# Attention weights times values: each product as two, with 64 queries in each half of the array's columns

## The chip, the cores and the metric

The kernel runs on one core of one Trainium2 chip. The metric is the device time of one execution in microseconds. Three runs of the kernel before gave 2975.11, 2975.8 and 2978.62 us, a median of 2975.8 us.

## The reference

The reference is three transformer blocks on 512 tokens of width 1024, in float32. The change touches two of their attentions, both with heads of 64 values.

The second block has a dilated attention with 3 groups of 16 heads. A query sees keys of its own residue class only. After a reordering of tokens, group 0 is a band of 128-key blocks (a block of 128 queries sees its own block and the one before), and in groups 1 and 2 each block of 128 queries sees one block of 128 keys:

```python
lse = jax.nn.logsumexp(scores, axis=-1)
p = jnp.exp(scores - lse[..., None])
out = jnp.einsum('bnrhqk,bnkrhd->bnqrhd', p, vv)
```

The third block has an attention of 8 heads over chosen keys, causal, where block i of 128 queries sees i + 1 blocks of keys:

```python
p = jax.nn.softmax(logits, axis=-1)
return jnp.einsum('bqhk,bqkhd->bqhd', p.astype(vs.dtype), vs)
```

The changed instructions are the last product of each: weights (queries by keys) times values (keys by 64).

## The kernel before, in words

The order of every engine's work is written out by hand, as one Python generator for each engine and stage. Engines meet only at semaphores: `wait_ge` on one, `then_inc` on the other. `together` weaves two generators: each `yield n` of the attention lets the projection of the next pair of heads go n steps ahead. So on TensorE (`self.pe`) the attention of a pair stands in pieces between projection steps of the next pair (`pe_qkv`), and a step is two weight blocks with three matmuls each.

Projections use a split of f32 into two float32r parts: `project` (lines 346 to 353) issues for each block of 128 weights three matmuls over 512 tokens, on the full 128 rows and 128 columns. In a trace the tiles are called `xs_hi`, `xs_lo`, `h_hi`, `slot_hi` and so on. `slot` is the weight stream; `slot_hi` comes from ScalarE (line 318) and `slot_lo` from GpSimd (line 330). All matmuls but the transposes go through the helper `mm`, so their line is 344; the transposes have line 362.

A pair of heads goes these steps in `pe_dilated_attend`: scores of 64 rows (the head dimension) for each of the two heads e, into banks 4 and 5; VectorE adds the distance term and subtracts the maximum; ScalarE takes the exponential into `E`; TensorE transposes `E` into banks 6 and 7; ScalarE copies it into `PT`, keys on partitions and queries on the free axis; TensorE multiplies `PT` as weights with `V` as the moving operand, 65 columns wide: 64 values and a column of ones, which gives the sum of the weights. VectorE copies the result, 128 queries on partitions, into `O` (line 2181). In group 0 this happens for blocks 0 and 1 and then for blocks 2 and 3 (`nt` is 2), in groups 1 and 2 for all four blocks at once. Between the heads of the last round lies a `yield 1`, that is, one projection step; behind the second head follow the transposes of the next pair's values.

`pe_dsa_attend` in the last block does the same for one block of queries i at a time, with 1 to 4 blocks of keys, both heads in one bank (bank 3). VectorE divides by the sums (line 3055) into `o`, which TensorE transposes (line 2981).

Both matmul operands are plain f32 here. For each such call the chip executes two pairs of weight load and matmul, so that a trace holds twice as many as the code has calls.

Elsewhere, in the first block, `product` (lines 366 to 375) issues products of 64 by 64: alternately from partitions 0 to 63 to output partitions 0 to 63, and from 64 to 127 to 64 to 127.

Of the kernel before, what the change touches and what calls it, by code (L numbers as in the profile page):

```python
# [13 lines left out]
P = 128  # L14
# [6 lines left out]
HD = 64  # L21
# [237 lines left out]
class Kernel:  # L259
# [95 lines left out]
    def project_slot(self, out, hi, lo, b0, n, rhs, r0=0, first=True, last=True):  # L355

        return self.project(out, [hi[:, b0 + k, :] for k in range(n)], [lo[:, b0 + k, :] for k in range(n)],
                            [rhs[0][:, r0 + k, :] for k in range(n)], [rhs[1][:, r0 + k, :] for k in range(n)], first, last)

    def transposes(self, bank, src, n=4):  # L360
        for c in range(n):
            ins = self.pe.transpose(bank[:, c * P:(c + 1) * P], src[:, c * P:(c + 1) * P], self.c("ident"))  # L362
        return ins
# [1635 lines left out]
    def pe_dilated_attend(self, g, pair, par):  # L1999
        pe, s, b, u = self.pe, self.s, self.dl, 8 * g + pair  # L2000
        nt, kw = (2, 2 * P) if g == 0 else (4, P)
        q, key = b["q"][:, par, :], b["k"][:, par, :]
        V = b["V"][:, par, :, :].rearrange("p k (a c) -> p k a c", a=2)
        yield 1
        pe.wait_ge(*s["moved"]("g", "q", u))
        pe.wait_ge(*s["copied"]("g", "v", u))
        for first in range(0, TT, nt):
            for e in (0, 1):
                hp, bank = slice(e * HD, e * HD + HD), self.bank[4 + e]
                if first:  # L2010
                    pe.wait_ge(*s["weighed"]("g", u, first - nt, e))
                elif u:
                    pe.wait_ge(*s["weighed"]("g", u - 1, 2 if u <= 8 else 0, e))
                for n in range(nt):
                    i = first + n
                    if g == 0 and i == 0:
                        self.mm(bank[:, 0:P], q[hp, 0:P], key[hp, 0:P])
                        ins = self.mm(bank[:, P:2 * P], q[hp, 0:P], key[hp, 0:P])
                    else:
                        keys = slice((i - 1) * P, (i + 1) * P) if g == 0 else slice(i * P, (i + 1) * P)  # L2020
                        ins = self.mm(bank[:, n * kw:(n + 1) * kw], q[hp, i * P:(i + 1) * P], key[hp, keys])
                ins.then_inc(*s["scored"].mark("g", u, first, e))
            if g == 2 and pair >= 2:
                self.pe_merge(pair - 2)
            yield 3 if g == 0 else 6
            for e in (0, 1):
                pe.wait_ge(*s["exped"]("g", u, first, e))
                self.transposes(self.bank[6 + e], b["E"][:, e, :]).then_inc(*s["turned"].mark("g", u, first, e))
                yield 1 if g == 0 else 2
            for e in (0, 1):  # L2030
                pe.wait_ge(*s["pt_moved"]("g", u, first, e))
                for n in range(nt):
                    i = first + n
                    out = self.bank[4 + e][:, n * (HD + 1):(n + 1) * (HD + 1)]
                    blocks = [(n, i)] if g else [(2 * n, i - 1), (2 * n + 1, i)][i == 0:]
                    for z, (blk, kt) in enumerate(blocks):
                        ins = self.mm(out, b["PT"][:, e, blk * P:(blk + 1) * P], V[:, kt, e, :], z == 0, z == len(blocks) - 1)
                ins.then_inc(*s["mixed"].mark("g", u, first, e))
                if first + nt == TT and e == 0:
                    yield 1  # L2040
        if u == 23:
            self.pe_merge(pair - 1)
            yield 8
            self.pe_merge(pair)
# [892 lines left out]
    def pe_dsa_attend(self, pair, par):  # L2937
        pe, s, b, out = self.pe, self.s, self.ds, self.bank[3]
        q, key = b["q"][:, par, :], b["k"][:, par, :]
        V = b["V"][:, par, :, :].rearrange("p k (a c) -> p k a c", a=2)  # L2940

        def scores(i):
            for e in (0, 1):
                if i:
                    pe.wait_ge(*s["added"]("a", pair, i - 1, e))
                hp = slice(e * HD, e * HD + HD)
                self.mm(self.bank[4 + e][:, 0:(i + 1) * P], q[hp, i * P:(i + 1) * P], key[hp, 0:(i + 1) * P]).then_inc(
                    *s["scored"].mark("a", pair, i, e))

        yield 2  # L2950
        pe.wait_ge(*s["moved"]("a", "q", pair))
        pe.wait_ge(*s["copied"]("a", "v", pair))
        if pair == 0:
            pe.wait_ge(*s["dve_step"]("hm", 2))
            pe.wait_ge(*s["rooted"]("m", 2))
        scores(0)
        yield 2
        if pair == 0:
            self.pe_head_norm(3)
        for i in range(TT):  # L2960
            if i + 1 < TT:
                scores(i + 1)
            for e in (0, 1):
                pe.wait_ge(*s["exped"]("a", pair, i, e))
                self.transposes(self.bank[6 + e], b["E"][:, e, :], i + 1).then_inc(*s["turned"].mark("a", pair, i, e))
            if pair == 0 and i == 0:
                pe.wait_ge(*s["dve_step"]("hm", 3))
                pe.wait_ge(*s["rooted"]("m", 3))
            yield 1
            if i:  # L2970
                pe.wait_ge(*s["moved"]("a", "o", pair, i - 1))
            elif pair:
                pe.wait_ge(*s["moved"]("a", "o", pair - 1, TT - 1))
            pe.wait_ge(*s["pt_moved"]("a", pair, i, 1))
            for e in (0, 1):
                for k in range(i + 1):
                    ins = self.mm(out[:, e * P:e * P + HD + 1], b["PT"][:, e, k * P:(k + 1) * P], V[:, k, e, :], k == 0, k == i)
            ins.then_inc(*s["mixed"].mark("a", pair, i))
            yield 1
            pe.wait_ge(*s["weighed"]("a", pair, i))  # L2980
            pe.transpose(out[:, 2 * P:3 * P], b["o"][:, i % 2, :], self.c("ident")).then_inc(*s["turned"].mark("a", "o", pair, i))
# [357 lines left out]
```

## Time and profile before

| | us |
|---|---|
| median of 3 runs | 2975.8 |
| profiled execution | 2978.92 |
| its span, first to last instruction | 2977.5 |
| TensorE matmuls busy | 2822.0 (95%), 15800 |
| TensorE weight loads busy | 2254.3 (76%), 15800 |
| VectorE busy | 1275.8 (43%) |
| ScalarE busy | 1059.8 (36%) |
| GpSimd busy | 1214.5 (41%) |

The profile is of one execution. PE is TensorE's matmuls, PEld its weight loads, DVE VectorE, ACT ScalarE, POOL GpSimd. Matmuls are pipelined and their recorded ends are modelled, so that durations of neighbours overlap: what a matmul costs in a stream is the distance between starts. The mean granted TensorE clock is 0.981 of full speed.

### The profile page before, as it was taken

What the parts mean: (1) busy time and instruction counts of PE and PEld (TensorE: products, weight loads), DVE (VectorE), ACT (ScalarE), POOL (GpSimd) and SP (SyncE); (2) the same over time, 40 slices, a digit from 0 to 9 for tenths busy, and PEclk for the clock granted to TensorE, in tenths of its full rate; (3) what the DMA queues carried; (4) which work ended last, traced back from release to release, by engine and by line L of the source; (5) the groups of instructions that cost most, each with busy time, mean ns of one, the idle gap of its engine ahead of it and who ended that gap; (6) DMA issues with size and microseconds to landing.
All of it is one profiled execution on the core that took longest, in us unless ns stands there. A gap on an engine that the chain in (4) does not pass through costs nothing.

```text
span 2977.5 us, 37721 instructions
## 1 busy us (share of the span) xinstructions
PE 2822.0 (95%) x15800; PEld 2254.3 (76%) x15800; DVE 1275.8 (43%) x2058; ACT 1059.8 (36%) x1613; POOL 1214.5 (41%) x1012
## 2 busy tenths in 40 slices
PE   7999979989989999899989999999989999999998
PEld 5888856669868888688868888888755756788886
DVE  3322054474453220546224442344525887466621
ACT  4222244532342222333233333233435334444422
POOL 5444543230154445445433333334444312455553
PEclk9999999999999999999989999999999999999999
DMA  3222211110012223222212122232221211222232
GB/s 141 99 99 83 93 65 58 66 58 18 25 62 99 99 87 96 86 99 96 101 51 71 64 74 84 85 93 78 90 85 57 68 43 50 71 87 99 94 96 78
DMA packets 39770, 234.57 MB, mean 79 GB/s; under 512 B 4264, under 2 KB 4520, under 8 KB 19120
## 3 DMA queue, kind: packets, MB, share of 16 engines
q1 hardware_dynamic: 37104, 224.66, 22.2%
q10 hardware_dynamic: 2496, 7.50, 0.9%
q8 instruction: 125, 2.05, 0.3%
q14 instruction: 45, 0.37, 0.0%
HBM read 227.86 MB, written 4.28 MB: 78 GB/s over the span
## 4 chain that ended last, share of the span: by engine, by line
PE 85%; DVE 9%; ACT 3%; POOL 2%; issue 1%; DMA 0%; SPq 0%; ACTq 0%; DVEq 0%; POOLq 0%
PE bank L344 83%; PE bank L362 2%; POOL slot_lo L330 1%; DVE h_lo L572 1%; DVE x L586 1%; ACT slot_hi L318 1%; DVE y L584 1%; POOL acc L1966 1%; DVE S L3025 1%; DVE S L3030 1%; DVE st L3032 0%; DMA slot<-in_wstream 0%; ACT L519 0%; DVE qk L2527 0%; ACT e L993 0%
## 5 line engine op out<-in xcount | busy, mean ns | idle before, releaser
L330 POOL TENSOR_TENSOR slot_lo<-slot,slot_hi 128x512 fp32r<-128x512 f32 (+2 forms) x964 | 1150.3, 1225 | 1684.4 <-ACT slot_hi L318 1684.4
L344 PE MATMUL bank<-h_hi,slot_hi 128*128 128x512 f32 (+1 forms) x1544 | 628.4, 407 | 69.0 <-DVE h_lo L572 40.8
L318 ACT CAST slot_hi<-slot 128x1024 fp32r<-128x1024 f32 (+2 forms) x482 | 426.3, 933 | 539.5 <-PE bank L344 532.7
L344 PE MATMUL bank<-h_hi,slot_lo 128*128 128x512 f32 (+1 forms) x1544 | 610.5, 395 | 0.0
L344 PE MATMUL bank<-h_lo,slot_hi 128*128 128x512 f32 (+1 forms) x1544 | 610.4, 395 | 0.0
L344 PEld LDWEIGHTS bank<-h_hi,slot_hi 128*128 128x128 f32 (+1 forms) x1544 | 293.2, 190 | 166.3 <-issue 62.3
L344 PE MATMUL bank<-xs_hi,slot_hi 128*128 128x512 f32 x896 | 365.6, 408 | 14.5 <-DVE xs_lo L572 14.4
L344 PE MATMUL bank<-xs_hi,slot_lo 128*128 128x512 f32 x896 | 351.3, 392 | 0.0
L344 PE MATMUL bank<-xs_lo,slot_hi 128*128 128x512 f32 x896 | 350.6, 391 | 0.0
L344 PEld LDWEIGHTS bank<-h_hi,slot_lo 128*128 128x128 f32 (+1 forms) x1544 | 293.6, 190 | 65.4 <-issue 0.9
L344 PEld LDWEIGHTS bank<-h_lo,slot_hi 128*128 128x128 f32 (+1 forms) x1544 | 293.6, 190 | 60.8 <-issue 3.5
L344 PE MATMUL bank<-act_hi,slot_hi 128*128 128x512 f32 x656 | 256.5, 391 | 0.1
L344 PE MATMUL bank<-act_hi,slot_lo 128*128 128x512 f32 x656 | 255.2, 389 | 0.0
L344 PE MATMUL bank<-act_lo,slot_hi 128*128 128x512 f32 x656 | 255.2, 389 | 0.0
L344 PEld LDWEIGHTS bank<-xs_hi,slot_hi 128*128 128x128 f32 x896 | 169.2, 189 | 55.4 <-issue 17.5
L344 PEld LDWEIGHTS bank<-xs_hi,slot_lo 128*128 128x128 f32 x896 | 169.0, 189 | 37.4
L344 PEld LDWEIGHTS bank<-xs_lo,slot_hi 128*128 128x128 f32 x896 | 169.7, 189 | 30.2
L344 PEld LDWEIGHTS bank<-act_hi,slot_hi 128*128 128x128 f32 x656 | 123.1, 188 | 26.4 <-issue 1.2
L344 PEld LDWEIGHTS bank<-act_lo,slot_hi 128*128 128x128 f32 x656 | 123.1, 188 | 26.2 <-issue 0.7
L344 PEld LDWEIGHTS bank<-act_hi,slot_lo 128*128 128x128 f32 x656 | 123.1, 188 | 25.8
L2101 ACT ACTIVATE E<-S 128x512 f32<-128x512 f32 x64 | 40.5, 632 | 195.9 <-DVE S L2170 195.9
L2181 DVE COPY O<-bank 128x130 f32<-128x130 f32 (+1 forms) x64 | 23.1, 362 | 192.1 <-PE bank L344 192.1
(428 smaller groups left out, 3406.2 us busy)
## 6 DMA issues: line engine op xcount, KB each, us to landing
slot<-in_wstream SPq DMA_DIRECT2D x159, 1024.0 KB, 4.9
slot<-in_wstream SPq DMA_DIRECT2D x48, 704.0 KB, 4.2
slot<-in_wstream SPq DMA_DIRECT2D x33, 512.0 KB, 3.7
group_natural<-O ACTq DMA_DIRECT2D x1, 2112.0 KB, 13.1
O<-group_natural ACTq DMA_DIRECT2D x4, 528.0 KB, 10.6
x<-in_x SPq DMA_DIRECT2D x2, 1024.0 KB, 10.2
skew<-bias_by_distance ACTq DMA_DIRECT2D x1, 2048.0 KB, 10.8
out_x<-x SPq DMA_DIRECT2D x2, 1024.0 KB, 4.4
```

Of the source, the lines that this page charges most:

```text
L318: act.copy(self.slot_hi[n % 2][:, half], self.slot[n % 2][:, half]).then_inc(*self.s["slot_hi"].mark(n, k))
L330: ins = pool.tensor_tensor(self.slot_lo[n % 2][:, piece], self.slot[n % 2][:, piece], self.slot_hi[n % 2][:, piece].bitcast(F32), ALU.subt ...
L344: return self.pe.matmul(out, w, rhs, start=start, stop=stop, skip_group_check=True)
L362: ins = self.pe.transpose(bank[:, c * P:(c + 1) * P], src[:, c * P:(c + 1) * P], self.c("ident"))
L572: dve.scalar_tensor_tensor(h[1][:, n, :], self.x[:, n, :], scale, h[0][:, n, :].bitcast(F32), ALU.mult, ALU.subtract).then_inc(*s["dve_lo" ...
L584: dve.tensor_tensor(y[:, n, :], y[:, n, :], b["rstd"][:], ALU.mult).then_inc(*s["normed"].mark(tag, n))
L586: dve.tensor_tensor(self.x[:, n, :], self.x[:, n, :], y[:, n, :], ALU.add).then_inc(*s["x_done"].mark(tag, n))
L1966: pool.tensor_tensor(acc[:], y[:, 0, :] if k == 1 else acc[:], y[:, k, :], ALU.add).then_inc(*s["pool_gathered"].mark(tag, k))
L2101: act.activation(b["E"][:, e, :], b["S"][:, e, :], ACT.Exp).then_inc(*s["exped"].mark("g", u, first, e))
L2181: dve.tensor_copy(of_head(e, first, slice(0, HD + 1)), self.bank[4 + e][:, 0:nt * (HD + 1)].rearrange("p (n c) -> p n c", c=HD + 1)).then_inc(
L3025: dve.scalar_tensor_tensor(S, self.bank[4 + e][:, 0:W], self.l3["rt"][:, i:i + 1], b["bias"][:, pair * 2 + e, T - W:T], ALU.mult, ALU.add) ...
L3030: dve.tensor_tensor(S, S, self.l3["sel"][:, i, 0:W], ALU.add).then_inc(*step.mark())
```

## The change

A new helper `weigh` issues each product of attention weights with values as two calls of `mm`: one with the first 64 columns of the weights (64 queries), which writes output partitions 0 to 63, and one with the other 64, which writes partitions 64 to 127. Both take the same 65 columns of `V`. It takes the place of `mm` in the dilated attention and in the last block's attention. The semaphore is still raised by the last call; waits, buffers and the order of everything else are unchanged.

```diff
+    def weigh(self, out, weights, values, first, last):
+
+        for half in (slice(0, HD), slice(HD, P)):
+            ins = self.mm(out[half, :], weights[:, half], values, first, last)
+        return ins
...
                     for z, (blk, kt) in enumerate(blocks):
-                        ins = self.mm(out, b["PT"][:, e, blk * P:(blk + 1) * P], V[:, kt, e, :], z == 0, z == len(blocks) - 1)
+                        ins = self.weigh(out, b["PT"][:, e, blk * P:(blk + 1) * P], V[:, kt, e, :], z == 0, z == len(blocks) - 1)
...
                 for k in range(i + 1):
-                    ins = self.mm(out[:, e * P:e * P + HD + 1], b["PT"][:, e, k * P:(k + 1) * P], V[:, k, e, :], k == 0, k == i)
+                    ins = self.weigh(out[:, e * P:e * P + HD + 1], b["PT"][:, e, k * P:(k + 1) * P], V[:, k, e, :], k == 0, k == i)
```

The first-block attention at line 950, where `V` is the weights, is left as it is.

## Rows read from the trace of the kernel before

**Rows 1.** The page's chain that ended last: shares of the span.
```profile
PE 85%; DVE 9%; ACT 3%; POOL 2%; issue 1%; DMA 0%; SPq 0%; ACTq 0%; DVEq 0%; POOLq 0%
PE bank L344 83%; PE bank L362 2%; POOL slot_lo L330 1%; DVE h_lo L572 1%; DVE x L586 1%; ACT slot_hi L318 1%; DVE y L584 1%; POOL acc L1966 1%; DVE S L3025 1%; DVE S L3030 1%; DVE st L3032 0%; DMA slot<-in_wstream 0%; ACT L519 0%; DVE qk L2527 0%; ACT e L993 0%
```

**Rows 2.** Busy time by stretch, with counts, clock, DMA share and GB/s.
```profile
core 0: us, PE busy (x) PEld busy (x) DVE busy (x) ACT busy (x) POOL busy (x), PEclk, DMA share, GB/s
...
1567.00:1780.00 213.00, 212.22 (x1171) 175.22 (x1170) 91.21 (x180) 72.70 (x119) 70.51 (x72) 1.00 0.19 63
1780.00:2130.00 350.00, 350.00 (x1904) 293.85 (x1903) 146.11 (x289) 116.49 (x180) 127.55 (x128) 1.00 0.28 91
...
2440.00:2570.00 130.00, 113.87 (x601) 84.35 (x600) 87.55 (x224) 52.30 (x109) 28.59 (x27) 0.98 0.14 49
```

**Rows 3.** TensorE's waits from 2440 to 2570 us: total, times, longest.
```profile
PE bank L2981 <- DVE o L3055: 8.4, 11, 2.1
...
PE bank L344 <- ACT PT L3007: 1.4, 3, 0.5
```

**Rows 4.** Instructions that read PT: minimum, median, maximum in ns; first and last start.
```profile
L344 PEld LDWEIGHTS bank<-V,PT x640: 186/192/192, 1588.6 to 2565.0; 128*128 128x128 f32 x160
L344 PE MATMUL bank<-V,PT x640: 217/275/295, 1588.8 to 2565.1; 128*128 128x65 f32 x160
```

**Rows 5.** Timeline of matmuls from 1598.8 us: start, length in us, what, count.
```profile
1598.85 0.40 PE L344 MATMUL bank<-xs_hi,slot_hi 128*128 128x512 f32 x1
1599.08 0.39 PE L344 MATMUL bank<-xs_lo,slot_hi 128*128 128x512 f32 x1
1599.31 0.39 PE L344 MATMUL bank<-xs_hi,slot_lo 128*128 128x512 f32 x1
1599.54 1.00 PE L344 MATMUL bank<-V,PT 128*128 128x65 f32 x8
1600.35 0.48 PE L344 MATMUL bank<-xs_hi,slot_hi 128*128 128x512 f32 x1
1600.66 0.39 PE L344 MATMUL bank<-xs_lo,slot_hi 128*128 128x512 f32 x1
...
1601.59 0.39 PE L344 MATMUL bank<-xs_hi,slot_lo 128*128 128x512 f32 x1
1601.82 1.00 PE L344 MATMUL bank<-V,PT 128*128 128x65 f32 x8
1602.66 0.66 PE L362 MATMUL bank<-const,vT 128*128 128x128 f32 x4
```

**Rows 6.** The same in the last block's attention, first block of queries.
```profile
2448.37 0.39 PE L344 MATMUL bank<-h_hi,slot_lo 128*128 128x512 f32 x1
2448.60 0.56 PE L344 MATMUL bank<-V,PT 128*128 128x65 f32 x4
2448.97 0.47 PE L344 MATMUL bank<-h_hi,slot_hi 128*128 128x512 f32 x1
2449.28 0.39 PE L344 MATMUL bank<-h_lo,slot_hi 128*128 128x512 f32 x1
```

**Rows 7.** Weight loads of 64 columns, first block, columns as in rows 4.
```profile
L344 PEld LDWEIGHTS bank<-near_t,near x256: 129/135/135, 650.4 to 764.5; 64*64 64x64 f32 x128
```

**Rows 8.** Timeline of matmuls around 64x64 products of the first block.
```profile
649.63 0.40 PE L344 MATMUL bank<-h_hi,slot_lo 128*128 128x512 f32 x1
649.95 0.68 PE L344 MATMUL bank<-near,near_t 64*64 64x64 f32 x16
650.47 0.63 PE L344 MATMUL bank<-near_t,near 64*64 64x64 f32 x16
651.03 0.50 PE L344 MATMUL bank<-h_hi,slot_hi 128*128 128x512 f32 x1
651.37 0.40 PE L344 MATMUL bank<-h_lo,slot_hi 128*128 128x512 f32 x1
...
652.30 0.39 PE L344 MATMUL bank<-h_hi,slot_lo 128*128 128x512 f32 x1
...
653.14 0.63 PE L344 MATMUL bank<-pw_t,pw 64*64 64x64 f32 x16
653.61 0.63 PE L344 MATMUL bank<-Ww,pw_t 64*64 64x64 f32 x16
...
654.51 0.40 PE L344 MATMUL bank<-h_lo,slot_hi 128*128 128x512 f32 x1
```

**Rows 9.** Timeline of matmuls, group 0: first two blocks, then scores.
```profile
1588.56 0.39 PE L344 MATMUL bank<-xs_hi,slot_lo 128*128 128x512 f32 x1
1588.79 1.45 PE L344 MATMUL bank<-V,PT 128*128 128x65 f32 x12
1590.17 1.58 PE L344 MATMUL bank<-k,q 64*128 64x256 f32 x8
1591.68 0.50 PE L344 MATMUL bank<-xs_hi,slot_hi 128*128 128x512 f32 x1
1592.02 0.40 PE L344 MATMUL bank<-xs_lo,slot_hi 128*128 128x512 f32 x1
```

**Rows 10.** Weight loads in the stretch of rows 5.
```profile
1598.85 0.19 PEld L344 LDWEIGHTS bank<-xs_lo,slot_hi 128*128 128x128 f32 x1
```

## The prediction

> **What bounds the kernel now.** I read the page's chain that ended last first [rows 1]: TensorE holds 85% of it, and line 344, the helper that issues every product, 83%. Then the busy time by stage [rows 2]: from 1567 to 1780 us TensorE is busy 212.2 of 213.0 us and from 1780 to 2130 us all of 350.0 us, at a granted clock of 1.00, while the other engines are busy less than half. This is the dilated attention, woven into the projections of the next pair. In the last block's attention (2440 to 2570 us) TensorE is busy 113.9 of 130 us. There it waits 8.4 us in 11 waits for the normalised output and 1.4 us in 3 for the transposed weights [rows 3]. So where the changed products stand, a microsecond of TensorE is a microsecond of the kernel.
>
> The products themselves are 640 weight loads and 640 matmuls in the trace [rows 4]: 320 calls, each of which the chip runs as two passes, a load and a matmul in each. The calls are 112 in dilation group 0 (8 pairs, 2 heads, 7 blocks), 128 in groups 1 and 2 (16 pairs, 2 heads, 4 blocks) and 80 in the last block (4 pairs, 2 heads, 1+2+3+4 blocks).
>
> **What a product costs now.** In [rows 5] eight passes of one head (4 calls) stand between projection matmuls, which otherwise start 0.23 us apart. From the last projection matmul before (1599.31) to the second after (1600.66) are 1.35 us; less two ordinary intervals this leaves 0.89 us, so 0.222 us a call, 0.111 us a pass. The run with 2 calls gives the same: 2448.37 to 2449.28 less 0.46 is 0.45 us [rows 6]. What fills 0.111 us? A load of 128 columns is recorded with 192 ns and one of 64 with 135 ns [rows 4, 7]. That difference of some 0.055 us for 64 columns makes about 0.107 us for 128, and the 65 streamed columns need less, as 64 of them pass in 0.058 us on a tile below. So the weight load is the limit, and the stream lies beside it. This is what the change can win: it halves the load of each instruction, though not their sum.
>
> **What the change does.** Each call becomes two, with 64 weight columns each, which write partitions 0 to 63 and 64 to 127. The passes become 1280, each with a load of half the columns and a stream of the same 65. Loads and streams of one half come to 320 x 2 x 0.058, which is 37 us; two halves one after the other need 74 us, against 71 us now (320 x 0.222). All gain hangs on whether the two halves of the array work at the same time.
>
> **Price of a pass in the new form.** No row shows two tiles with the same 128 rows and different columns. The nearest are the 64x64 products of the first block: they alternate between rows 0 to 63 with columns 0 to 63 and rows 64 to 127 with columns 64 to 127, and have f32 weights of 64 columns and a stream of 64. In [rows 8] sixteen passes take 0.47 us (653.14 to 653.61), 0.029 us each, 0.058 us for each tile: load and stream of a tile overlap, and the two tiles run beside each other. Lower bound: 0.029. Upper bound: two tiles in turn with load and stream exposed, 0.111 as a full pass now. Between them stands 0.058, tiles in turn with the load hidden. I take 0.029, because its row has the same load size, the same stream, the same order of calls and two different column halves; only the rows differ.
>
> **Price of the switch.** Projections and transposes use the whole array, and the trace shows that a change of shape waits for the array to empty. Before a 64x64 group the last projection matmul starts at 649.63 and the first small one at 649.95, 0.32 instead of 0.23. Behind 32 passes stands 651.03, and the next projection matmul at 651.37 is 0.34 later, for its first load is not hidden [rows 8]. Whole: 649.63 to 651.37 is 1.74, less 0.46 is 1.28 us; the group with 48 passes takes 652.30 to 654.51, 2.21 less 0.46, 1.75 us. So 16 passes more cost 0.47 and the fixed part is 1.28 - 0.94 = 0.34 us for in and out. The score products of 64 rows pay the same already: 1.51 us for 8, then 0.34 to the next projection matmul [rows 9].
>
> The Trainium skill (TensorEngine Tiling (Array Packing), Key Properties) says that a new tiling mode drains the engine and that tiles load weights and multiply in parallel. The rows agree with the first, and with the second for tiles that differ in rows too; for one set of rows no run here shows it yet. TensorE: Matmul & The Clock Gate (Measured speedup vs the span model) gives 2.38 times for three column tiles. As an estimate from that page two such tiles would reach 1.59 instead of 2, a pass 0.0365 us, and the sum below would be 2.5 us of gain instead of 11.8.
>
> **The sum.** A run of n calls in one go, between full-array work, costs now 0.222n and then 0.1175n + 0.34.
> - 24 runs of 4 (first head; group 0's second half and groups 1 and 2), projection before and behind: 0.34 - 0.418 = -0.08 each, -1.9 us.
> - 24 runs of 4 (second head) with transposes behind. Now the projection matmul at 1601.59 to the transposes at 1602.66 are 1.07 us [rows 5]. Then 0.32 + (1.08 - 16 x 0.0294) = 0.93. That is -0.14 each, -3.4 us.
> - 8 runs of 6 (group 0, first two blocks) with scores behind, where a switch stands already. Now 1588.56 to 1590.17, 1.61 us [rows 9]; then 0.32 + (1.08 - 8 x 0.0294) = 1.165. That is -0.44 each, -3.5 us.
> - Last block, 4 times a run of 2, 4, 6 and 8: +0.13, -0.08, -0.29, -0.50, together -0.74, -3.0 us. The waits for the normalised output do not take this back, since VectorE starts it when the last product ends and that comes earlier too.
> Sum: -11.8 us on 2978.92 us, the profiled execution's own time (span 2977.5), which gives 2967.1. That execution lies 3.1 us above the median of the runs shown, so for the median I predict 2975.8 - 11.8 = 2964.0 us.
>
> What hides nothing: 640 more passes add instructions to fetch, and the 64x64 stage already runs one load and one matmul every 0.029 us, so I price this at zero. The copies of the result wait for the same last call; they read the same partitions. In the last block the clock is at 0.98 over 130 us [rows 2], which is some 5 us at 1.2 instead of 2.4 GHz; one such stretch more or less moves the sum by up to 3 us.
>
> **Rivals.**
> 1. Columns in turn (slower). The two halves share their 128 rows, and the array may take loads and matmuls of one set of rows in order. Then the second half's load starts only when the first half's last pass runs, and passes follow at 0.058. Place: every run. Price: 1280 x 0.0294 = +37.6 on the sum above, so +25.8, 3001.6 us. It decides from a pass of 0.0386 on (0.0294 + 11.8/1280). For it: all tiles that overlap in the rows differ in rows. Against it: the first 16 passes of a 64x64 group take 0.52 us (649.95 to 650.47), 0.05 more than the later 16 [rows 8]. That is one exposed load for both tiles, so the second tile does not wait there until the first has begun its second pass.
> 2. Load and stream one after another within a tile (much slower): 0.111 a pass, 1280 x 0.082 = +104.5, together +92.7, 3068.5 us. Against it: now 0.111 holds a load of about 0.107 and a stream of about 0.054 on the same rows, which must overlap; and the load behind a projection matmul is recorded at the start of that matmul, 1598.85 and 1598.85 [rows 5, 10]. The Trainium skill (TensorE: Matmul & The Clock Gate, What overlaps and what doesn't) says that weight loads overlap matmuls in flight only when the row groups differ. By that rule it would come out here; the trace contradicts it for the whole array, and leaves it open between column halves.
> 3. No difference: partial overlap, passes between 0.034 and 0.043 us, or a gain that the switches eat. It gives 2970 to 2982 us. The thin margin speaks for it: at n = 4 a run wins 0.08 of 0.89 us.
> 4. The second half starts only after the first half's second pass, then both overlap: +0.05 in each of 72 runs, +3.6, 2967.6 us. It is inside my case's own range.
>
> **Chances.** Overlapping halves (with 4) 0.58; in turn 0.27; load and stream exposed 0.06; between, 0.09. The likeliest case's own range is 2959 to 2971: 11.8 with 3 for the clock and 2 for the prices on one side, and on the other rival 4 and 3 for the clock. The range goes up to rival 1 with 3 us, 3005, as what is above it holds less than 1 in 10. Changes under 0.2%, 6 us, can hardly be told from none here. Faster by more: 0.59; within: 0.09; slower: 0.32.
>
> **What would show it.** Right: runs of 4 calls whose 16 matmuls start 0.029 us apart on the average, loads near 135 ns, 0.32 us before and 0.34 us behind a run, a group-0 pair shorter by 0.66 us, a pair of groups 1 and 2 by 0.22 us. The score, transpose and projection groups stay as they are. Wrong: starts 0.058 us apart (rival 1) or 0.111 (rival 2), or a switch that costs clearly more than 0.34 us; at 0.5 us the gain is gone.

## The result and the profile after

The changed kernel takes 2973.0 us in the median of 20 runs, the kernel before beside it 2976.8 us, also of 20. The ratio is 0.9984, with a 95% interval of 0.9978 to 0.9991, so the gain is some 4.8 us by the ratio (2.7 to 6.5) and 3.7 us at the medians. I had forecast 11.8 us. The sign is right and the time lies in the range, but the gain is between a third (medians) and two fifths (ratio) of what I promised, and 0.16% is less than the 0.2% that I called "within", a case to which I had given a chance of 0.09.

The profiled execution took 2973.51 us. The page shows the span, the busy time of two engines, and the chain's shares; the same lines of before are the 2977.5 us of span and [rows 1]:

```profile
span 2972.2 us, 39001 instructions
PE 2813.2 (95%) x16440; PEld 2218.1 (75%) x16440; DVE 1277.0 (43%) x2058; ACT 1059.5 (36%) x1613; POOL 1213.7 (41%) x1012
...
PE 84%; DVE 9%; ACT 4%; POOL 2%; issue 1%; DMA 0%; SPq 0%; ACTq 0%; DVEq 0%; POOLq 0%
PE bank L344 82%; PE bank L368 2%; POOL slot_lo L330 1%; DVE h_lo L578 1%; DVE x L592 1%; ACT vT L873 1%; ACT slot_hi L318 1%; DVE y L590 1%; POOL acc L1972 1%; DVE S L3031 1%; DVE S L3036 1%; DVE st L3038 0%; DMA slot<-in_wstream 0%; ACT L525 0%; DVE qk L2533 0%
```

TensorE still holds the end, with 84 instead of 85%. What is new among the chain's entries is "ACT vT L873" with 1%: ScalarE's copy of the value product, which was not listed before. It is the key to the largest error of the prediction.

The instructions that read the weights, where [rows 4] had 640 of each kind (minimum, median, maximum in ns; first and last start):

```profile
L344 PEld LDWEIGHTS bank<-V,PT x1280: 132/138/139, 1588.5 to 2559.7; 128*64 128x64 f32 x183
L344 PE MATMUL bank<-V,PT x1280: 219/222/272, 1588.5 to 2559.7; 128*64 128x65 f32 x183
```

So the program issues 1280 passes with half the columns each, and a load takes 138 ns instead of 192.

The timeline of matmuls in the dilated attention (start, length in us, what, count), to be held against [rows 9] and [rows 5]:

```profile
1588.16 0.40 PE L344 MATMUL bank<-xs_hi,slot_lo 128*128 128x512 f32 x1
1588.49 0.92 PE L344 MATMUL bank<-V,PT 128*64 128x65 f32 x24
1589.45 1.48 PE L344 MATMUL bank<-k,q 64*128 64x256 f32 x8
1590.86 0.50 PE L344 MATMUL bank<-xs_hi,slot_hi 128*128 128x512 f32 x1
...
1598.49 0.40 PE L344 MATMUL bank<-xs_hi,slot_lo 128*128 128x512 f32 x1
1598.81 0.69 PE L344 MATMUL bank<-V,PT 128*64 128x65 f32 x16
1599.43 0.50 PE L344 MATMUL bank<-xs_hi,slot_hi 128*128 128x512 f32 x1
1599.77 0.40 PE L344 MATMUL bank<-xs_lo,slot_hi 128*128 128x512 f32 x1
...
1600.71 0.39 PE L344 MATMUL bank<-xs_hi,slot_lo 128*128 128x512 f32 x1
1601.03 0.69 PE L344 MATMUL bank<-V,PT 128*64 128x65 f32 x16
1601.78 0.65 PE L368 MATMUL bank<-const,vT 128*128 128x128 f32 x4
```

Read as the prediction read before: the first head's run stands from 1598.49 to 1599.77, 1.28 us, less 0.46 is 0.82 us, against 0.89 before and 0.81 forecast. The switch in is 0.32 us, the one out 0.34. In the single records of this run the first loads of both halves start 6 ns apart, the pairs follow at 0.058 us, and the 16 matmuls need 0.465 us from the first start to the last, in each of the 48 runs of 4 calls. The second head's run does not gain: from 1600.71 to the transposes at 1601.78 are 1.07 us, and it was 1.07 us before.

To see where the rest went I measured the distance between the same projection matmuls in both traces, part by part. The parts are named by the time of before; each number is the part's length less its length in the first profile of before, in us.

| kernel | 0 to 640 | 640 to 1588 | dilated, to 2125 | 2125 to 2250 | 2250 to 2448 | last block, to 2566 | 2566 to 2600 | whole span |
|---|---|---|---|---|---|---|---|---|
| after | -0.3 | 0.0 | -5.04 | +2.4 | 0.0 | -2.21 | 0.0 | -5.3 |
| after again (e6) | -1.5 | +0.1 | -5.04 | +2.4 | -0.1 | -2.11 | 0.0 | -6.0 |
| before again (e5) | -2.8 | 0.0 | +0.11 | 0.0 | 0.0 | +0.05 | +0.1 | -2.5 |

Three things are to be seen. The code up to 1588 us is the same in all three, and the first 640 us alone differ by 2.8 us: so much can one execution differ from another. The dilated part and the last block repeat to within 0.1 us in two profiles of one kernel, so there even a single profile says much. And 2.4 us of the gain are given back right behind the dilated part, in code that was not changed.

### The profile page after: what moved, and what is told of

Same layout as the page of the kernel before. It is cut to its first block, busy times and chain, and to the rows that moved or that the text cites. A ratio compares the mean times of both kernels' runs of the same rounds, so it can differ in the third digit from the quotient of the medians.

```text
span 2972.2 us, 39001 instructions
## 1 busy us (share of the span) xinstructions
PE 2813.2 (95%) x16440; PEld 2218.1 (75%) x16440; DVE 1277.0 (43%) x2058; ACT 1059.5 (36%) x1613; POOL 1213.7 (41%) x1012
## 4 chain that ended last, share of the span: by engine, by line
PE 84%; DVE 9%; ACT 4%; POOL 2%; issue 1%; DMA 0%; SPq 0%; ACTq 0%; DVEq 0%; POOLq 0%
PE bank L344 82%; PE bank L368 2%; POOL slot_lo L330 1%; DVE h_lo L578 1%; DVE x L592 1%; ACT vT L873 1%; ACT slot_hi L318 1%; DVE y L590 1%; POOL acc L1972 1%; DVE S L3031 1%; DVE S L3036 1%; DVE st L3038 0%; DMA slot<-in_wstream 0%; ACT L525 0%; DVE qk L2533 0%
```

## The experiments

**e1, both halves on one set of columns.** Same count and size of instructions, but the second half writes the same output partitions as the first, so this kernel leaves out the results of partitions 64 to 127 and its output is another.

```
-            ins = self.mm(out[half, :], weights[:, half], values, first, last)
+            ins = self.mm(out[0:HD, :], weights[:, half], values, first, last)
```

> Both halves of each product write output partitions 0 to 63, so both use the same half of the array's columns; partitions 64 to 127 are not computed (this part of the computation is changed). Theory (the gain of a pass comes from the two column halves working at once): passes start 0.058 us apart instead of 0.029 on the average, a run of 4 calls takes 0.93 instead of 0.47 us. 1280 passes x 0.029 = +37 us on the changed kernel, less some 4 us of waits behind runs that this covers, so about +33, and +26 us (+22 to +30) on the kernel before. Rival (the small loads alone bring it, the halves would not need to be different): the time of the changed kernel, 2973 us.

Measured: 3002.0 us, ratio 1.0086 (1.0071 to 1.0101), 25 us over before. Its timeline of a run of 4 calls:

```profile
1604.05 0.40 PE L344 MATMUL bank<-xs_hi,slot_lo 128*128 128x512 f32 x1
1604.38 1.15 PE L344 MATMUL bank<-V,PT 128*64 128x65 f32 x16
1605.45 0.50 PE L344 MATMUL bank<-xs_hi,slot_hi 128*128 128x512 f32 x1
```

From the run's first matmul to the next projection are 1.07 us, where the changed kernel has 0.62 (1598.81 to 1599.43). The instructions differ only in the column half and in the output partitions that go with it. That both halves now write one place is not what costs: in e11 (below) passes of one half stand 0.058 us apart too, also where the next call writes another place in the bank. So the halves do work side by side, and without that nothing pays for the change. The time lies within the 22 to 30 us expected over before. That it is also the first rival's 3001.6 us is luck: it is 29 us over the changed kernel, where the rival's sum had 37.6, and the changed kernel is 9 us slower than that sum's base.

**e2, the second head's four calls whole again in every pair.**

```
-    ins = self.weigh(out, ...)
+    ins = (self.mm if first + nt == TT and e == 1 else self.weigh)(out, ...)
```

> As the changed kernel, but the second head's last run of each of the 24 dilated pairs (4 calls, transposes of the next values behind it) is left as one product each. Theory (these transposes wait for ScalarE's copy of the values, which comes 1.06 us after the last projection matmul whatever stands between): the time from that projection matmul to the transposes stays 1.06 to 1.07 us, the stretch of the dilated attention stays within 0.4 us of the changed kernel's. Rival (the sum of the prediction, 0.14 us won in each): 24 x 0.14 = 3.4 us longer than the changed kernel in that stretch.

Measured: 2974.6 us, ratio 0.9994 (0.9984 to 1.0005). The dilated part is 5.07 us shorter than in before, and the changed kernel's is 5.04 us shorter. The 24 split runs that I had priced at 3.4 us are worth nothing. The timeline, where the changed kernel has 1600.71, 1601.03 and 1601.78:

```profile
1600.48 0.39 PE L344 MATMUL bank<-xs_hi,slot_lo 128*128 128x512 f32 x1
1600.71 1.00 PE L344 MATMUL bank<-V,PT 128*128 128x65 f32 x8
1601.55 0.66 PE L368 MATMUL bank<-const,vT 128*128 128x128 f32 x4
```

With whole calls the transposes stand 1.07 us behind the projection matmul too. What they wait for is in ScalarE's timeline, first of before, then of after (in brackets: idle time ahead, and what ended it):

```profile
1602.02 0.59 ACT L867 COPY vT<-bank 128x512 f32<-128x512 f32 x1 [2.79 <-PE bank L344]
```

```profile
1601.14 0.58 ACT L873 COPY vT<-bank 128x512 f32<-128x512 f32 x1 [2.63 <-PE bank L344]
```

The transposes read vT. The copy starts 0.43 us behind the start of the last projection matmul, which writes what it copies (1601.59 to 1602.02 before [rows 5], 1600.71 to 1601.14 after), and ends at 1602.61 and 1601.72; the transposes start at 1602.66 and 1601.78, 0.05 and 0.06 us later. Before, the eight passes and the copy were done at nearly the same moment. No list of waits shows this: from 1580 to 2125 us it is empty for TensorE before and after. In the changed kernel the last pass starts 0.17 us earlier behind the projection matmul than in before (0.79 and 0.96 us), but its recorded end, which is modelled, reaches 1601.72, where the copy ends.

**e3, both heads in one run.** If the copy is the bound there, four calls beside it are free and the run has to be longer to gain. The point at which the projections come in between the heads is moved ahead of both, for TensorE and for VectorE.

```
+            if first + nt == TT:
+                yield 1
             for e in (0, 1):
...
-                if first + nt == TT and e == 0:
-                    yield 1
```

> As the changed kernel, but in the last round of each dilated pair the projection step that stood between the two heads' products stands before both, so one run of 8 split calls takes the place of two of 4. Theory: one switch in and out is saved (0.34 us and the rest of the first head's run is added to the second's), and the run covers the wait for the copy of the values: transposes 1.40 us behind the projection matmul instead of 1.06, against 0.82 us saved at the first head; 24 x (0.82 - 0.34) = 11.5 us less than the changed kernel, so 15 to 19 us less than the kernel before. Rival (switches are hidden by something else, or the heads' copies of the result come late and stall the next pair): within 3 us of the changed kernel.

Measured: 2964.7 us, ratio 0.9959 (0.9945 to 0.9973), 12.2 us under before. The dilated part is 16.5 us shorter than before's, 11.4 beyond the change's own, as expected. The whole gain came out below the 15 to 19 that I had put down.

```profile
1604.68 0.39 PE L344 MATMUL bank<-xs_hi,slot_lo 128*128 128x512 f32 x1
1605.00 1.15 PE L344 MATMUL bank<-V,PT 128*64 128x65 f32 x32
1606.09 0.66 PE L368 MATMUL bank<-const,vT 128*128 128x128 f32 x4
```

Both heads and their switch take 1.41 us up to the transposes, against 0.82 + 1.07 = 1.89 apart: 0.48 less, 24 times. The copy (0.43 + 0.58 us) now ends inside the run, and the copy of vT is gone from the entries of the chain.

**e7, the same join in the kernel before** (whole calls, the edit of e3).

> The kernel before with the projection step ahead of both heads' products, nothing split. Theory (what the joined kernel won over the changed one, 11.4 us in the dilated attention, was the second switch and the uncovered wait, which the unsplit kernel does not have): within 1.5 us of the kernel before in the dilated attention. Rival (the order itself is better): some 11 us less there.

Measured: 2980.9 us beside 2978.4 of before, ratio 1.0005 (0.9994 to 1.0017), the dilated part 1.8 us shorter, a little more than the 1.5 expected at most. So the 11.4 us belong to the join and the split together. Joined whole calls save 1.8 us, split calls apart 5.0, and both 16.5.

**e4, only the dilated products split.** The last block keeps whole calls.

```
-    ins = self.weigh(out[:, e * P:e * P + HD + 1], ...)
+    ins = self.mm(out[:, e * P:e * P + HD + 1], ...)
```

> The change in the dilated attention alone; the last block's attention as before. Theory (the traces add up by place: -5.0 us in the dilated attention, -2.3 in the last block's): this kernel is 5.0 us shorter between its first and last product of the dilated attention, the last block's stretch is that of the kernel before within 0.2 us; its time is 2 to 6 us below the kernel before, since stretches at the lower clock elsewhere move the total by 2 us and more. Rival (my prediction's sum): -8.8 us in the dilated attention.

Measured: 2978.6 us, ratio 1.0004 (0.9994 to 1.0013). That missed: the dilated part does gain its 4.98 us, but 2.5 us are lost again from 2125 to 2250 us, 0.4 in the last block (0.2 at most were expected) and 2.8 between 2566 and 2600, all in code that is as before. The time, expected 2 to 6 us under before, is 1.5 over it.

**e5 and e6, both kernels once more.** Is what is given back an accident of one execution?

> The kernel before, unchanged, profiled a second time. Theory (outside the two changed stretches the traces differ by where the stretches at the lower clock fall, and that differs from execution to execution): the parts from 2125 to 2250 us and from 2566 to 2600 us, which were 2.4 and 0 us longer in the changed kernel's profile and 2.4 and 1.6 to 2.8 us longer in the experiments', come out longer here too, or the first 640 us differ by several us from the first profile. Rival (the change itself lengthens these parts, by the time at which they begin): within 0.3 us of the first profile in each of them.

> The changed kernel, unchanged, profiled a second time. Theory: -5.0 us in the dilated attention and -2.2 in the last block's within 0.2 us, as in its first profile, and other parts that differ from it by up to some us with the stretches at the lower clock. Rival (the stretches themselves vary): one of the two differs by over 0.5 us.

It is not: the table above shows it in both profiles of the changed kernel and in neither of before. e6 has a ratio of 0.9977 (0.9965 to 0.9989), e5 0.999 (0.9978 to 1.0002). My theory of a clock that falls at random is gone for this part. It may stand for the first 640 us, and from 2566 to 2600 us e2 is 1.6 us longer than before, although it is shifted like the changed kernel to within 0.1 us.

**e9, split calls only where a run has six calls, and in the last block from its second query block on.**

```
+    ins = (self.weigh if nt == 2 and first == 0 else self.mm)(out, ...)
...
+    ins = (self.weigh if i else self.mm)(out[:, e * P:e * P + HD + 1], ...)
```

> Split are only the runs of 6 calls (group 0, first two blocks) and in the last block those of 4, 6 and 8; all other runs are left whole. Theory A (what is given back between 2125 and 2250 us depends on where that part begins against the steps of the granted clock; these lie at fixed distances from the first product of the dilated attention in all ten profiles so far, and low stretches are 3.4 us long or twice or three times that): the dilated attention is 8 x 0.41 = 3.3 us shorter, which is almost one such stretch, so the part comes out as in the kernel before, within 0.3 us, where shifts of 5.0 and of 1.8 us both gave back 2.4. Theory B (any shortening gives it back): +2.4 us there. By A the profile is 3.3 + 2.4 = 5.7 us shorter outside the first 640 us, by B 3.3.

Measured: 2974.9 us, ratio 0.9991 (0.9979 to 1.0003). The dilated part is 3.35 us shorter, and from 2125 to 2250 us nothing is given back (+0.05), as theory A said. But 2.7 us come on top from 2566 to 2600, so that outside the first 640 us the profile is 3.1 us shorter, where A had 5.7 and B 3.3: B's total came out by a loss that neither had. What happens behind the dilated part is seen at the first product of the next stage, which has waited 4.57 us. In the timeline of before, of after, and of e9 the first starts, with the change of speed at their end:

```profile
2156.51 0.76 PE L344 MATMUL bank<-parts_hi,slot_hi 128*128 128x512 f32 x1 [4.57 <-DVE parts_lo L779]
2157.07 0.63 PE L344 MATMUL bank<-parts_lo,slot_hi 128*128 128x512 f32 x1
...
2159.63 0.44 PE L344 MATMUL bank<-parts_lo,slot_hi 128*128 128x512 f32 x1
2159.91 0.40 PE L344 MATMUL bank<-parts_hi,slot_lo 128*128 128x512 f32 x1
```

```profile
2151.07 0.77 PE L344 MATMUL bank<-parts_hi,slot_hi 128*128 128x512 f32 x1 [4.57 <-DVE parts_lo L785]
2151.63 0.63 PE L344 MATMUL bank<-parts_lo,slot_hi 128*128 128x512 f32 x1
...
2155.47 0.60 PE L344 MATMUL bank<-parts_lo,slot_hi 128*128 128x512 f32 x1
2155.90 0.40 PE L344 MATMUL bank<-parts_hi,slot_lo 128*128 128x512 f32 x1
```

```profile
2152.98 0.76 PE L344 MATMUL bank<-parts_hi,slot_hi 128*128 128x512 f32 x1 [4.56 <-DVE parts_lo L785]
...
2155.68 0.60 PE L344 MATMUL bank<-parts_hi,slot_hi 128*128 128x512 f32 x1
2156.10 0.41 PE L344 MATMUL bank<-parts_lo,slot_hi 128*128 128x512 f32 x1
```

Matmuls of this form start 0.43 us apart at 1.2 GHz and 0.23 us apart at 2.4 GHz. Before has 3.1 us of slow starts (2156.51 to 2159.63), the changed kernel 4.8 (2151.07 to 2155.90), e9 3.1 (2152.98 to 2156.10). The first eleven intervals take 4.83 us in after; before they end at about 2160.60, which is 4.09. That is 0.74 us, the first piece of the 2.4. The rest lies some 60 us later, in a group of 16 matmuls (start, length, as above, first before, then after):

```profile
2214.96 7.70 PE L344 MATMUL bank<-sq,const 128*128 128x512 f32 x16 [2.17 <-ACT sq L512]
```

```profile
2210.31 9.32 PE L344 MATMUL bank<-sq,const 128*128 128x512 f32 x16 [2.17 <-ACT sq L518]
```

It takes 1.62 us more. There the busy time by stretch (length, PE busy and count, granted clock, DMA share, GB/s) has in before a stretch at 1.00 and one at 0.50, and in after two short stretches near 0.5, where part of the first was at full speed before:

```profile
2215.20:2218.70 3.50, 3.50 (x8) 1.00 0.00 0
2228.00:2238.30 10.30, 7.52 (x18) 0.50 0.29 102
```

```profile
2210.50:2214.00 3.50, 3.50 (x5) 0.51 0.00 0
2224.10:2227.70 3.60, 2.90 (x6) 0.53 0.00 0
2227.70:2233.60 5.90, 2.83 (x11) 1.00 0.40 124
```

In 2210.50 to 2214.00 the changed kernel gets five matmuls done, where before had eight in the same 3.5 us; that is the 1.6 us. Behind 2224 us the low clock comes earlier and full speed comes back earlier too, and these two cancel: the shift between the same matmuls is 3.03 us at 2227.37 and again at 2241.25 us of before.

The amount depends on how far the dilated part has moved forward, but not in proportion:

| kernel | dilated part against before | 2125 to 2250 |
|---|---|---|
| e1 | +19.6 | +1.9 |
| e11 | +7.0 | 0.0 |
| before again | +0.1 | 0.0 |
| e7 | -1.8 | +2.4 |
| e9 | -3.35 | +0.1 |
| after, e2, e4, e6 | -5.0 | +2.4 |
| e10 | -5.6 | +2.6 |
| e3, e8 | -16.5 | +2.9 |

That the clock's record is another wherever time is given back is shown. In before, before again, e9 and e11 the next stage's first product meets a short low stretch and the group of 16 none. In the changed kernel (twice), e2, e3, e4, e7, e8 and e10 the first low stretch is twice as long and the group of 16 meets a further one; in e1 the first is short, but the group meets one too. What makes the clock fall at one point and not at another stays open.

**e8, the joined heads with the last block's first query block whole.** The edits of e3 and, in the last block, that of e9.

> The joined kernel, and in the last block the first block of queries (runs of 2 calls) left unsplit. Theory (a run of n calls costs 0.117n + 0.34 split and 0.222n whole, so 2 calls lose 0.13 us): 4 x 0.13 = 0.5 us less in the last block's stretch than the changed kernel, -2.7 us against the kernel before; the dilated attention at -16.5 us; time 11 to 19 us below the kernel before. Rival (short runs gain as well, as the wait behind them hides the switch): the last block's stretch stays at -2.2 us.

Measured: 2961.9 us, ratio 0.9939 (0.9919 to 0.9959), the best version, 16.5 us under before at the medians. The last block is 2.47 us shorter than in before, against 2.21 in the changed kernel. Forecast were 2.7 if a run of two calls loses by the split, 2.2 if not. It lies in the middle. e9, with the same last block, has 2.45, and e2 and e3, with the changed kernel's, 2.1 and 2.3: so leaving the two calls whole seems to bring some 0.3 us and not 0.5, though profiles of one kernel differ by 0.1.

**e10, quarters: 4 calls of 32 queries each.**

```
-        for half in (slice(0, HD), slice(HD, P)):
-            ins = self.mm(out[half, :], weights[:, half], values, first, last)
+        for q in range(4):
+            quarter = slice(32 * q, 32 * q + 32)
+            ins = self.mm(out[quarter, :], weights[:, quarter], values, first, last)
```

> Each product as four calls of 32 queries, one in each quarter of the columns. Theory (a pass of a half is bound by the stream of 65 columns, 0.054 us, and the load of 64 columns, 0.053, alike): the smaller load wins nothing, four passes run beside each other in 0.058 us, a run of 4 calls keeps its 0.47 us from first to last matmul, and only the first exposed load gets 0.027 us shorter, 72 x 0.027 = 2 us at most; time within 3 us of the changed kernel. Rival (instructions are the limit: each takes a slot of its own): a load and matmul pair has 0.0145 us; if it needs 0.02, a run of 4 calls takes 0.64 us, 320 x 0.044 = +14 us.

Measured: 2973.6 us, ratio 0.9991 (0.9982 to 1.0). The dilated part is 5.57 us shorter than before, 0.5 beyond the halves.

```profile
1594.31 0.66 PE L344 MATMUL bank<-V,PT 128*32 128x65 f32 x32
1594.90 0.50 PE L344 MATMUL bank<-xs_hi,slot_hi 128*128 128x512 f32 x1
```

32 passes take 0.59 us up to the next projection, 16 passes of twice the width take 0.62. In the single records they need 0.443 us from the first start to the last, a pass each 0.014 us. So the number of instructions was no limit at 0.029 us. A tile has a pass each 0.057 us, where it was 0.058 in the halves, although a load is recorded with 110 ns instead of 138. So the loads no longer hold the halves; what is left is the stream of 65 columns, whose width no run changed, so this part is argued. Halving the load once more brings only the shorter exposed first one.

**e11, the halves apart in order: all calls of the first half, then all of the second.**

```
+                for half in (slice(0, HD), slice(HD, P)):
+                    for n in range(nt):
...
+                            ins = self.mm(out, b["PT"][:, e, blk * P:(blk + 1) * P][:, half], V[:, kt, e, :], ...)
```

> The changed kernel with another order of the same calls: all first halves of a run, then all second halves. Theory (the array takes calls of the other column half past those that wait, as the traces show for one call): for runs of 4 calls, the second half's 8 passes start beside the first half's if it looks far enough ahead, and the run keeps 0.47 us from first to last matmul. Rival (it looks ahead by few instructions only): they start when the first half's are nearly through, the run takes up to 0.92 us, as with both halves in the same columns, and the dilated attention is up to 24 us longer than the changed kernel's.

Measured: 2986.7 us, ratio 1.0035 (1.0023 to 1.0047), slower than before. The last block has the same new order. The dilated part is 7.0 us longer than in before, 12.1 longer than in the changed kernel, half of the rival's 24.

```profile
1595.15 0.97 PE L344 MATMUL bank<-V,PT 128*64 128x65 f32 x16
1596.05 0.51 PE L344 MATMUL bank<-xs_hi,slot_hi 128*128 128x512 f32 x1
```

The run takes 0.90 us up to the next projection, between the 0.62 of alternating halves and the 1.07 of e1. In the single records a matmul whose load is exposed is 0.27 us long and the others 0.22. The second such one, which must be the second half's first, starts 0.288 us behind the first one, when five of the first half's eight passes have begun: it starts ahead of three passes that were issued before it, and no earlier. So here the two halves overlap only where their instructions lie close together in the order.

## Why the prediction was right or wrong

**Right: the two halves work side by side, and their prices.** A pass at 0.029 us (0.465 us for 16), 0.32 us in, 0.34 us out, loads near 135 ns (138), the first head's run at 0.82 us against 0.81. The 24 runs gave 1.7 us for 1.9 (5.04 in the changed kernel less 3.35 in e9, which leaves them whole). The 64x64 rows [rows 8] were the right neighbour, though they differ in rows too. The Trainium skill (TensorEngine Tiling (Array Packing), Key Properties) says that tiles load and multiply in parallel; e1 shows it here for two tiles with one set of rows, as 1.07 us became 0.62. From the first start to the last it is 0.924 against 0.465 us, a factor of 1.99, where the prediction's estimate from the speedups in the Trainium skill (TensorE: Matmul & The Clock Gate, Measured speedup vs the span model) had been 1.59. (With its pass of 0.0365 us the prediction's sum leaves 2.7 us of gain and not 2.5, a slip.)

On one set of rows loads and streams overlap. Loads are recorded with 0.192, 0.138 and 0.110 us for 128, 64 and 32 columns, so the step from 64 to 32 is 0.028 us shorter; yet a tile's pass goes only from 0.058 to 0.057 us (e1, e10), so the load lies beside the stream. And in e11 matmuls start ahead of ones issued earlier. The Trainium skill (TensorE: Matmul & The Clock Gate, What overlaps and what doesn't) says that weight loads overlap matmuls in flight only when the row groups differ, and that matmuls start and end in program order; in these runs the first does not hold, nor does the second for the starts in e11. The prediction's 0.107 us for a load of 128 columns was right in size, though its 0.055 us for 64 columns would make 0.110; the recorded lengths of after (192 less 138 ns) make 0.108.

**Wrong: the second head's runs, 3.4 us forecast, none found.** This step failed outright and is the largest error. I took the 1.07 us up to the transposes as TensorE's own work, 8 passes and the start. It was also, to a few hundredths, the time of ScalarE's copy behind the same projection matmul, on which the transposes depend. I had asked what was late next for the waits in the last block and not here. The question would have been answered by one line of ScalarE's timeline: the copy ends at 1602.61 and the transposes start at 1602.66. e2 shows the zero, and e3 shows that a run which covers the copy gains in full.

**Wrong: the clock, priced at 0 with 3 us to either side.** 2.4 us are given back from 2125 to 2250 us, in both profiles of the changed kernel and in neither of before. I looked for the clock's share in the last block and overlooked that the code behind a shortened part can meet other low stretches. The 3 us to either side did cover it.

**Mis-sized: the runs of six, 3.5 us forecast, 3.3 found.** Of 1.61 us I expected 1.165 to be left; from 1588.16 to 1589.45 are 1.29. The 8 score products behind them (1589.45 to 1590.86) then take 1.41 us instead of 1.51, so most of it comes back. The likely reason is in VectorE's timeline of the changed kernel, at the copy of the results:

```profile
1589.11 0.64 DVE L2187 COPY O<-bank 128x130 f32<-128x130 f32 x2 [4.36 <-PE bank L344]
```

Two copies in 0.64 us: the first ends at about 1589.40, and the scores start 0.05 us later. Before, the same copy ended 0.26 us ahead of the scores (1590.17 in [rows 9]), so it was covered:

```profile
1589.61 0.30 DVE L2181 COPY O<-bank 128x130 f32<-128x130 f32 x1 [4.46 <-PE bank L344]
```

The scores of a head go into the bank that its copy reads. I didn't try this wait by itself, so it is argued and not shown.

**Mis-sized: the last block, 3.0 us forecast.** It is 2.2 us shorter in the profile. Against e4, which gives the cost of the same whole calls at the shifted place (+0.38), the split brings 2.6. TensorE's waits in the last block's attention rise a little where [rows 3] had 8.4 us (total, times, longest):

```profile
PE bank L2987 <- DVE o L3061: 9.2, 11, 2.1
...
PE bank L344 <- ACT PT L3013: 1.5, 3, 0.5
```

I had held that these waits don't take the gain back. They rise by 0.8 us, which is the size of what is missing, but not all of it need be theirs: e4, with whole calls, already has 8.6 us of them and is 0.38 us longer than before, so a part comes with the shift and not with the split.

**The sum again.** 1.7 + 0 + 3.3 + 2.2 is 7.2 us, less 2.4 is 4.8, against 11.8. The ratio gives the same, with an interval of 2.7 to 6.5; that it agrees to a tenth is luck, since the first 640 us alone vary by more. By its time the result fell where I had put the third rival, 2970 to 2982 us. Half of that rival held, a gain that is eaten elsewhere, but not by the switches; its partial overlap did not, as passes stand at 0.029 us and not at 0.034 or more. The first rival's pass of 0.058 us is found in e1 alone, where both halves share their columns; the second (3068.5) nothing shows, and the fourth is refuted by the 6 ns between the first loads of both halves.

## What to carry to other kernels

When an instruction group ahead of a dependent one is to be made shorter, look at every producer of the dependent one, and not only at the engine that seems busy: here two ended so close to each other that the profile had no wait, and the second took over as soon as the first was shortened. Splitting these f32 products of 65 streamed columns into column halves pays by the length of an uninterrupted run (0.34 us fixed, 0.105 us saved per call), so first join runs and then split: apart 5.0 us, joined alone 1.8, both 16.5. To weigh a change of a few microseconds, compare the traces part by part between the same instructions; here most parts repeat to 0.1 us in two profiles of one kernel, while whole executions differ by several.

## What the hardware showed beyond that

- Split products gain in full only when the halves alternate in the order of issue. Alternating halves need 0.465 us for 16 passes, the same passes half after half 0.748, and on one half 0.924.
- At 32 columns a pass comes each 0.014 us, twice the rate of the halves, so neither fetch nor dispatch bound this kernel's 64-column form.
- Time saved can be given back by the clock in unchanged code behind it: 0 us at a shift of 3.35 us, 2.4 at 1.8 and at 5.0, 2.9 at 16.5; and where the part before it was 7.0 us longer, 0. From 2566 to 2600 us the same code differs by -0.5 to +2.8 us. Why at these shifts, and why the first 640 us differ between executions by -4.9 to +6.1 us from the first profile, stays open.
